# Turning a paged cache's rotary rows during the projection, and preparing the output projection within the last cache chunk

## The chip, the cores and the metric
One core of a Trainium2 chip. The metric is device time in microseconds of one execution: the median of three runs, and beside it one execution taken by the hardware profiler, from which all rows come.

## The reference
One inference step of a decoder layer: 1024 prompt tokens and 8 x 4 sample tokens, of which each sample sequence has 8192 earlier positions in a paged cache. All is float32.

```python
z = rmsnorm(x, norm1_g) @ w_in                      # 1056 rows, 1024 -> 4800 columns
z_q, z_kv, z_kr, z_u, z_v, z_ga, z_gb = split(z)
# sample attention: for each page of 128 positions, with m, l, acc carried
ck, kr = cache_ckv[pages], cache_krope[pages]       # 256 and 64 columns a position
s = (q_lat . ck + q_rope . kr) * ATTN_SCALE
p = exp(s - m_new);  l = l * alpha + sum(p);  acc = acc * alpha + p . ck
# both kinds of token
attn = (acc / l) . w_uv
v = rmsnorm(gelu(z_v), sgu_norm_g)
merged = sigmoid(z_ga) * attn + sigmoid(z_gb) * gelu(z_u) * (w_s v + b_s)
x2 = x + merged @ w_o
# then a mixture of 64 experts (two of each token), and a last rmsnorm
```

## The kernel before
One program, its engines' instruction streams written out by hand with semaphores between them. It has stages, at whose ends (`stage_end`) all four compute engines drain and wait for each other:

- **Projection** (to 596.0 us). Ten column blocks of w_in, each over 9 token tiles (8 of 128 rows and one of 32), `z_tile` at line 795 and 800. The last eight blocks are 512 wide: ScalarE applies gelu or sigmoid from a PSUM bank (two alternate) into one of two staging buffers `zst` (line 1393), SP stores it to the DRAM tensor `z_act` (line 627, the small tile 630). Numbered through these eight blocks the tiles are 0 to 71 here. ScalarE takes a tile when the store of the tile two before has landed, TensorE starts one when the tile two before is taken. In the first 36 of these tiles small units for attention lie between (lines 831 to 940). SP also loads the next block of w_in (2 MB, line 619) at each block's start.
- **Prompt attention** (596.7 to 941.5).
- **Cache attention** of the sample tokens (941.6 to 1274), 32 chunks of 16 pages' parts (2048 positions), four chunks to a sequence. GpSimd gathers a chunk's latent rows (2 MB, line 1625) and rotary rows (0.5 MB, line 1626) into one of four buffers once `weigh` of the chunk four before is done. TensorE turns it with `turn` (line 1007): 10 units of four 128x128 transposes, 8 of latent rows and 2 of rotary rows, over five PSUM banks; ScalarE copies the even units out (line 1410), VectorE the odd ones (line 1895). `score` (line 1016) multiplies queries and keys, VectorE takes the maximum (1907 to 1909), ScalarE exponentiates (1423), `turn_probs` (1023) turns the result, ScalarE copies it (1427), `weigh` (1032) multiplies by the latent rows. TensorE's order within a chunk is: six units of the next chunk, turned probabilities, four units, weigh, scores of the next chunk.
- **Output projection, norm and router** (1274 to 1480), nine token tiles: ScalarE's `v_stat` (1439, 1441), VectorE's `v_norm` (1968, 1970), TensorE's `mix` (1106), VectorE's `merge` (1976 to 1983) with GpSimd's `gate_attn` (1645), TensorE's `turn_merged` (1113) and `out_product` (1123). Ahead of them the eight sequences' partial sums are brought together: `merged_max`, `merged_sum`, `scale_parts`, `sum_parts`, `turn_latent`, `latent`, `values`.
- **Experts** (1480 to 2028), paced by the loads of 64 x 3 MB weights, and the **end** (to 2066).

The units of the cache stage and the copies that free their banks:

```python
turn_units = [("c", 0, 0), ("c", 0, 1), ("r", 0, 0), ("c", 1, 0), ("c", 1, 1),
              ("c", 2, 0), ("c", 2, 1), ("r", 1, 0), ("c", 3, 0), ("c", 3, 1)]
nc.scalar.copy(turned_at(u), bank(u % 5)).then_inc(kt_in[0], 1)
copy(turned_at(u), bank(u % 5)).then_inc(kt_in[1], 1)
```

## Time and profile before
| | us |
|---|---|
| median of 3 runs (2057.76 to 2064.58) | 2059.59 |
| profiled execution, its own time | 2068.19 |
| its span, first to last instruction | 2066.4 |
| TensorE busy (matmuls) | 1892.8 |
| VectorE, ScalarE, GpSimd busy | 594.6, 443.1, 274.8 |
| bytes moved by DMA | 400.28 MB, 194 GB/s over the span |

A timeline row gives start, duration, engine, line, operation, output<-input and the number of instructions; in brackets the idle time before it and what ended it. Matmuls are pipelined, so rows of TensorE overlap a little. A float32 matmul with both operands as values counts as two instructions, a transpose as one. PE is TensorE, DVE VectorE, ACT ScalarE, POOL GpSimd, SP the engine that only issues transfers.

### The profile page before, as it was taken

To read this page: it belongs to the slowest core of one execution; us is meant where nothing else is said; L and a number is where in the kernel's file an instruction comes from. 1 tells how busy PE (TensorE), PEld (TensorE's weight loads), DVE (VectorE), ACT (ScalarE), POOL (GpSimd) and SP (SyncE) were. 2 spreads that over 40 slices of the span, in tenths; PEclk is the share of its full clock that TensorE was granted. 3 is DMA by queue.
4 is the path that set the end of the run, shared out by engine and by line. 5 is a ranking of instruction groups with operands and counts; after the bars stand their busy time and mean duration, and the time that the engine had idled before them with its cause. 6 is when DMAs were issued, how large, how long until landed. Compare 5 with 4: busy or idle time off the path is not lost. (4 is left out here: it accounts for less than half of the span.)

```text
span 2066.4 us, 27202 instructions
## 1 busy us (share of the span) xinstructions
PE 1892.8 (92%) x10878; PEld 1122.3 (54%) x10878; DVE 594.6 (29%) x1362; ACT 443.1 (21%) x934; POOL 274.8 (13%) x420
## 2 busy tenths in 40 slices
PE   7999999999999999988999997999498888988884
PEld 5644444444445656755666664565365555555551
DVE  3110000000003334334555555566412211111116
ACT  3211111100013333222444443222111101111103
POOL 1021111000000000002222220122411211111100
PEclk9999999999999999998999998999699899999997
DMA  8212220222110000005777775435589999999986
GB/s 250 82 72 73 78 73 31 78 78 78 58 53 1 1 1 1 1 0 224 286 269 280 274 271 217 178 131 181 197 347 420 420 418 412 418 403 402 409 334 253
DMA packets 91425, 400.28 MB, mean 194 GB/s; under 512 B 22656, under 2 KB 28256, under 8 KB 60544
## 3 DMA queue, kind: packets, MB, share of 16 engines
q1 hardware_dynamic: 71040, 297.50, 36.9%
q0 software_dynamic: 20160, 101.24, 13.0%
q8 instruction: 68, 1.11, 0.2%
q14 instruction: 29, 0.24, 0.0%
q10 hardware_dynamic: 128, 0.20, 0.0%
HBM read 372.44 MB, written 46.88 MB: 203 GB/s over the span
## 5 line engine op out<-in xcount | busy, mean ns | idle before, releaser
L795 PE MATMUL psum<-arena 128*128 128x512 f32 (+1 forms) x1280 | 526.1, 566 | 0.0
L795 PEld LDWEIGHTS psum<-arena 128*128 128x128 f32 x1280 | 238.9, 189 | 259.2 <-issue 234.7
L1224 PE MATMUL psum<-arena 128*64 128x256 f32 (+1 forms) x2048 | 286.4, 414 | 66.2 <-DMA arena<-in_w_up_dram 65.7
L1224 PEld LDWEIGHTS psum<-arena 128*64 128x64 f32 (+1 forms) x2048 | 204.8, 156 | 137.9 <-issue 82.2
L1839 DVE COPY arena<-psum 128x512 f32<-128x512 f32 (+5 forms) x52 | 27.8, 545 | 522.2 <-PE psum L863 226.4
L1007 PEld LDWEIGHTS psum<-arena 128*128 128x128 f32 x1280 | 142.2, 142 | 29.3 <-issue 26.0
L1007 PE MATMUL psum<-arena 128*128 128x128 f32 x1280 | 153.8, 276 | 2.4 <-DVEq L1887 2.4
L1243 PE MATMUL psum<-arena 128*64 128x512 f32 (+1 forms) x512 | 131.3, 595 | 0.7 <-DVE arena L2153 0.7
L1393 ACT ACTIVATE arena<-psum 128x512 f32<-128x512 f32 (+1 forms) x72 | 40.5, 562 | 411.8 <-PE psum L795 401.0
L1410 ACT COPY arena<-psum 128x512 f32<-128x512 f32 x160 | 90.5, 587 | 176.5 <-PE psum L1007 176.5
L1895 DVE COPY arena<-psum 128x512 f32<-128x512 f32 x160 | 109.8, 692 | 36.3 <-PE psum L1007 33.7
L1123 PE MATMUL psum<-arena 128*128 128x512 f32 x256 | 111.6, 593 | 1.2 <-ACT arena L1445 1.2
L2149 DVE TENSOR_TENSOR arena<-arena,psum 128x256 f32<-128x256 f32 x36 | 15.2, 422 | 323.1 <-ACT arena L1507 323.1
L1706 POOL DMA_INDIRECT y_rows<-arena x36 | 40.7, 1131 | 413.5 <-DVE arena L2158 409.9
L1016 PE MATMUL psum<-arena 128*32 128x512 f32 (+1 forms) x768 | 92.6, 595 | 0.9 <-DVE arena L1895 0.9
L1507 ACT ACTIVATE arena<-psum 128x256 f32<-128x256 f32 x36 | 13.8, 384 | 338.9 <-PE psum L1224 338.9
L1243 PEld LDWEIGHTS psum<-arena 128*64 128x64 f32 (+1 forms) x512 | 45.1, 142 | 66.6 <-issue 63.6
L1123 PEld LDWEIGHTS psum<-arena 128*128 128x128 f32 x256 | 47.7, 189 | 59.5 <-issue 59.3
L889 PE MATMUL psum<-arena 128*128 128x512 f32 (+3 forms) x192 | 75.2, 515 | 3.0 <-ACT arena L1337 3.0
L1620 POOL COPY arena<-arena 128x1 uint32 (+1 forms) x32 | 5.9, 184 | 533.1 <-PEq L560 337.9
L915 PE MATMUL psum<-arena 128*128 128x128 f32 x576 | 73.4, 281 | 3.2 <-ACT arena L1365 1.5
L915 PEld LDWEIGHTS psum<-arena 128*128 128x128 f32 x576 | 69.9, 195 | 11.5 <-issue 6.2
(304 smaller groups left out, 1941.2 us busy)
## 6 DMA issues: line engine op xcount, KB each, us to landing
arena<-in_w_gate_dram SPq DMA_DIRECT2D x64, 1024.0 KB, 12.0
arena<-in_w_up_dram SPq DMA_DIRECT2D x64, 1024.0 KB, 20.6
arena<-in_w_down_dram SPq DMA_DIRECT2D x64, 1024.0 KB, 22.0
arena<-in_w_in_dram SPq DMA_DIRECT2D x8, 2048.0 KB, 7.9
z_act<-arena SPq DMA_DIRECT2D x64, 256.0 KB
arena<-z_act SPq DMA_DIRECT2D x8, 2048.0 KB, 10.4
arena<-in_x_prompt_dram SPq DMA_DIRECT2D x16, 512.0 KB, 4.8
arena<-y_rows SPq DMA_DIRECT2D x8, 1024.0 KB, 9.9
```

Source lines behind the costliest of these rows:

```text
L795: last = mm(out[:, 0:w], xn_t[:, k, t * P:t * P + P], w_blk[n % 2][:, k, 0:w], start=(k == 0), stop=(k == KD - 1))
L889: mm(outs[h], q_pair[p % 2][:, h, t * P:t * P + P], kv_pair[p % 2][:, h, c0:c0 + w], start=True, stop=False)
L915: last = mm(out[:, DV * h:DV * h + DV], prob_t[h][:, j, :], v_pair[p % 2][:, j, DV * h:DV * h + DV], start=(j == 0), stop=(j == t))
L1007: last = tr(bank(u % 5)[:, P * kk:P * kk + P], src, ident)
L1016: last = mm(bank(5)[RS * j:RS * j + RS, :], q_now[:, c, :] if c < 2 else qr_now[half, :], ck_t[:, c, j, :] if c < 2 else kr_tt[half, j // ...
L1123: last = mm(bank(4 + half), m_t[:, k, :], w_o_sb[:, k, 512 * half:512 * half + 512], start=(k == 0), stop=(k == KD - 1))
L1224: last = mm(bank(2 + u)[rows, DE * x:DE * x + DE], xg_t[u][:, k, rows], w_e[slot][x][:, k, :], start=(k == 0), stop=(k == KD - 1))
L1243: last = mm(bank(5 + half)[rows, :], h_t[:, f, rows], w_e[slot][2][:, f, 512 * half:512 * half + 512], start=(f == 0), stop=(f == 1))
L1393: A(zst[u][:, 0:w], bank(4 + u)[:, 0:w], func).then_inc(z_ev, 1)
L1410: nc.scalar.copy(turned_at(u), bank(u % 5)).then_inc(kt_in[0], 1)
L1706: pool.indirect_dma_start(y_rows, bass.IndirectOffsetOnAxis(ap=idx_row[s], axis=0), yo[s], None, bounds_check=last_slot, oob_is_err=False) ...
L1895: copy(turned_at(u), bank(u % 5)).then_inc(kt_in[1], 1)
```

## The change
Rotary rows: during the projection GpSimd gathers the rotary rows of all 32 chunks, VectorE turns them in blocks of 32x32, and SP stores them to a DRAM tensor `rope_turned`, two chunks behind each z store of tiles 42 to 57. In the cache stage SP loads each chunk's rows from there straight into the place of the keys; TensorE turns latent rows alone, 8 units over four banks, and the order of positions in a chunk changes with it. Tail: `w_o` is loaded in two halves after the last two weighings; `v_stat` of tiles 0 and 1 and GpSimd's gates of them stand ahead of the stage end; TensorE's first mix stands within `merged_max`, and the first output product is split around `sum_parts`.

```diff
+        pre = [attn_base + 5 * D]
+        kr_raw = [take(PG * DR, pre).rearrange("p (r n) -> p r n", r=PG) for _ in range(2)]
+        kr_b = [take(PG * DR, pre).rearrange("p (c m) -> p c m", c=2) for _ in range(2)]
+        rope_t = nc.dram_tensor("rope_turned", [NCH * P, PG * DR], F32, kind="Internal").ap()
...
-        turn_units = [("c", 0, 0), ("c", 0, 1), ("r", 0, 0), ("c", 1, 0), ("c", 1, 1),
-                      ("c", 2, 0), ("c", 2, 1), ("r", 1, 0), ("c", 3, 0), ("c", 3, 1)]
+        turn_units = [(j, c) for j in range(4) for c in range(2)]
...
+            def rope_store(n):
+                sp.wait_ge(rk_t, n + 1)
+                sp.dma_start(rope_t[P * n:P * n + P, :], kr_b[n % 2].rearrange("p c m -> p (c m)")).then_inc(rk_mv[n % 2], 16)
...
+                    for n in range(2):
+                        if FIRST_ROPE <= b * NT + t < FIRST_ROPE + NCH // 2:
+                            rope_store(2 * (b * NT + t - FIRST_ROPE) + n)
...
+            def rope_load(n):
+                if n >= 4:
+                    sp.wait_ge(c_s, n - 3)
+                sp.wait_ge(rk_mv[n % 2], 16 * PRE + 32 * (n // 2))
+                keys = rope_t[P * n:P * n + P, :].rearrange("(a f) (c m) -> c f a m", a=4, c=2)
+                for c in range(2):
+                    sp.dma_start(rope_home(n)[32 * c:32 * c + 32, :].rearrange("f (a m) -> f a m", a=4),
+                                 keys[c]).then_inc(rk_mv[n % 2], 16)
...
+            w_o_v = w_o[0].rearrange("(k p) n -> p k n", p=P)
+            for x in range(2):
+                sp.wait_ge(c_pv, NCH - 1 + x)
+                sp.dma_start(w_o_sb[:, 4 * x:4 * x + 4, :], w_o_v[:, 4 * x:4 * x + 4, :]).then_inc(wo_in, 16)
...
-            sp.dma_start(w_o_sb, w_o[0].rearrange("(k p) n -> p k n", p=P)).then_inc(wo_in, 16)
...
                     for kk in range(4):
...
-                        last = tr(bank(u % 5)[:, P * kk:P * kk + P], src, ident)
+                        last = tr(bank(u % 4)[:, P * kk:P * kk + P], ck[q][:, key_row(j, kk), P * c:P * c + P], ident)
...
+            def score(n, q, loads):
+                half = slice(DR * (q % 2), DR * (q % 2) + DR)
+                rope = rope_home(q).rearrange("p (a r k) -> p r a k", a=4, r=PG)
...
+                pe.wait_ge(rk_mv[q % 2], 16 * PRE + 32 * loads)
...
-                                  ck_t[:, c, j, :] if c < 2 else kr_tt[half, j // 2, :], start=(c == 0), stop=(c == 2))
+                                  ck_t[:, c, j, :] if c < 2 else rope[:, 4 * j:4 * j + 4], start=(c == 0), stop=(c == 2))
...
                 tr(bank(6)[0:NB, 0:P], m_all, ident).then_inc(n_pe, 1)
+                mix(0, 0)
...
             merged_max()
             merged_sum()
+            turn_merged(0, 0)
+            mix(1, 1)
+            pe.wait_ge(wo_in, 32)
+            out_product(0, halves=(0,))
             sum_parts()
-            mix(0, 0)
+            out_product(0, halves=(1,))
             turn_latent()
-            mix(1, 1)
-            turn_merged(0, 0)
-            pe.wait_ge(wo_in, 16)
-            out_product(0)
+            turn_merged(1, 1)
             values()
-            turn_merged(1, 1)
...
+            v_stat(0, 0, 1)
+            v_stat(1, 1, 1)
+            stage_end(act, 3)
...
+            pool.wait_ge(b_mm[0], groups_done(sched, ("G1", NTP))[0])
+            pool.wait_ge(b_mm[1], groups_done(sched, ("sR", 0))[1])
+            for n in range(NCH):
+                if n >= 2:
+                    pool.wait_ge(rk_t, n - 1)
+                off = bass.IndirectOffsetOnAxis(ap=page_int[:, n:n + 1].bitcast(U32), axis=0)
+                pool.indirect_dma_start(kr_raw[n % 2].rearrange("p r c -> p (r c)"), None, kr_g, off).then_inc(c_in[n % 2], 16)
...
-                pool.indirect_dma_start(kr[q].rearrange("p r c -> p (r c)"), None, kr_g, off).then_inc(c_in[q], 16)
...
+            for n in range(NCH):
+                dve.wait_ge(c_in[n % 2], 16 * (n // 2 + 1))
+                if n >= 2:
+                    dve.wait_ge(rk_mv[n % 2], 16 * (n // 2))
+                for c in range(2):
+                    last = V.transpose(kr_b[n % 2][:, c, :].rearrange("p (r k) -> p r k", r=PG),
+                                       kr_raw[n % 2][:, :, 32 * c:32 * c + 32])
+                last.then_inc(rk_t, 1)
...
             merged_max()
             merged_sum()
+            merge(0, 0)
+            v_norm(1, 1)
             scale_parts()
-            dve.wait_ge(uv_in, 32)
-            v_norm(0, 0)
-            v_norm(1, 1)
-            merge(0, 0)
-            latent()
             merge(1, 1)
             v_norm(2, 0)
             add_x(0, 0, 1)
+            latent()
```

The instruction rows at three places. First SP in the projection, from the load of a w_in block on (the tensor `z_act` is the z store, `rope_turned` the new one). Before:

```order
L627 DMA z_act<-arena 128x512 [waits z_taken] x8
L630 DMA z_act<-arena 4x32x128 [waits z_taken]
L619 DMA arena<-in_w_in_dram 128x8x512 [waits z_summed]
L627 DMA z_act<-arena 128x512 [waits z_taken] x8
L630 DMA z_act<-arena 4x32x128 [waits z_taken]
```

And of the change, from the same load on:

```order
L636 DMA arena<-in_w_in_dram 128x8x512 [waits z_summed]
L644 DMA z_act<-arena 128x512 [waits z_taken] x7
L631 DMA rope_turned<-arena 128x1024 [waits rope_blocks_turned] x2
L644 DMA z_act<-arena 128x512 [waits z_taken]
L631 DMA rope_turned<-arena 128x1024 [waits rope_blocks_turned] x2
L647 DMA z_act<-arena 4x32x128 [waits z_taken]
L631 DMA rope_turned<-arena 128x1024 [waits rope_blocks_turned] x2
L636 DMA arena<-in_w_in_dram 128x8x512 [waits z_summed]
```

Each z store from the seventh of this block on has two waiting stores behind it, and the next z store and the next weight block stand behind those.

Second TensorE in the last chunks of the cache stage (L1007 and L1042 are `turn`, L1023 and L1060 turned probabilities, L1032 and L1069 `weigh`, L1016 and L1053 `score`). Before:

```order
L1007 MATMUL psum<-arena 128x128 x24
L1023 MATMUL psum<-arena 128x128 x4
L1007 MATMUL psum<-arena 128x128 x16
L1032 MATMUL psum<-arena 32x256 x16
L1016 MATMUL psum<-arena 32x512 x12
```

And of the change:

```order
L1042 MATMUL psum<-arena 128x128 x24
L1060 MATMUL psum<-arena 128x128 x4
L1042 MATMUL psum<-arena 128x128 x8
L1069 MATMUL psum<-arena 32x256 x16
L1053 MATMUL psum<-arena 32x512 x12
```

The group behind the turned probabilities has 8 turns where it had 16; the rest stands as it did.

Third TensorE from the stage end to the second tile's output product (L1065, L1067 and L1102, L1105 are the maximum's turns, L1106 and L1144 `mix`, L1113 and L1151 `turn_merged`, L1123 and L1161 `out_product`, L1077 and L1115 `sum_parts`). Before:

```order
L1065 MATMUL psum<-arena 8x128
L1067 MATMUL psum<-arena 128x8
L1071 MATMUL psum<-arena 128x8
L1077 MATMUL psum<-arena 32x256 x8
L1106 MATMUL psum<-arena 128x128 x8
L1085 MATMUL psum<-arena 128x128 x4
L1106 MATMUL psum<-arena 128x128 x8
L1113 MATMUL psum<-arena 128x128 x8
L1123 MATMUL psum<-arena 128x512 x16
```

And of the change:

```order
L1102 MATMUL psum<-arena 8x128
L1144 MATMUL psum<-arena 128x128 x8
L1105 MATMUL psum<-arena 128x8
L1109 MATMUL psum<-arena 128x8
L1151 MATMUL psum<-arena 128x128 x8
L1144 MATMUL psum<-arena 128x128 x8
L1161 MATMUL psum<-arena 128x512 x8
L1115 MATMUL psum<-arena 32x256 x8
L1161 MATMUL psum<-arena 128x512 x8
```

The first mix now stands between the two turns of the maximum, and both mixes and half of the product stand ahead of the sums.

## Rows read from the trace of the kernel before
**Rows 1.** Windows by stage: start:end, length, busy of each engine, PEclk, DMA share, GB/s

```profile
105.40:596.70 491.30, 490.64 (x1692) 224.47 (x1684) 19.80 (x44) 57.16 (x115) 47.85 (x108) 1.00 0.19 68
425.00:482.00 57.00, 57.00 (x193) 25.76 (x192) 0.00 (x0) 4.94 (x10) 0.00 (x0) 1.00 0.21 75
...
941.60:960.00 18.40, 12.18 (x74) 6.68 (x75) 6.54 (x13) 0.41 (x1) 8.60 (x12) 0.55 0.94 372
960.00:1260.00 300.00, 299.12 (x3102) 202.39 (x3101) 162.12 (x346) 130.39 (x283) 58.49 (x84) 0.99 0.72 273
```

**Rows 2.** Timeline of one chunk of the cache stage, 1103 to 1115 us

```profile
1103.36 2.84 PE L1007 MATMUL psum<-arena 128*128 128x128 f32 x24
...
1104.53 1.52 DVE L1895 COPY arena<-psum 128x512 f32<-128x512 f32 x2
...
1106.03 0.60 PE L1023 MATMUL psum<-arena 128*128 128x128 f32 x4
...
1106.47 1.91 PE L1007 MATMUL psum<-arena 128*128 128x128 f32 x16
1106.67 0.59 ACT L1427 COPY arena<-psum 128x512 f32<-128x512 f32 x1
...
1108.31 1.94 PE L1032 MATMUL psum<-arena 128*32 128x256 f32 x32
...
1112.89 2.84 PE L1007 MATMUL psum<-arena 128*128 128x128 f32 x24
...
1114.50 1.96 DVE L1895 COPY arena<-psum 128x512 f32<-128x512 f32 x3
```

**Rows 3.** Groups by line: plain turns and turns that read every eighth element

```profile
L1007 PE MATMUL psum<-arena 128*128 128x128 f32 x1280 | 153.8, 276 | 2.4 <-DVEq L1887 2.4
...
L1212 PE MATMUL psum<-arena 128*128 128x128 f32 x288 | 42.2, 291 | 6.1 <-DMA arena<-xt_rows,arena 6.1
```

**Rows 4.** Timeline: the first chunk's turns and scores

```profile
959.60 6.60 PE L1007 MATMUL psum<-arena 128*128 128x128 f32 x40 [2.43 <-DVEq L1887]
...
967.07 2.92 PE L1016 MATMUL psum<-arena 128*32 128x512 f32 x24 [0.88 <-DVE arena L1895]
```

**Rows 5.** Projection: z stores of tiles 37 to 42; the small tile behind tile 61

```profile
L627 SPq DMA_DIRECT2D z_act<-arena x6: 319/320/320, 381.6 to 416.6; - x6
...
536.97 1.96 PE L800 MATMUL psum<-arena 128*32 128x128 f32 x64
```

**Rows 6.** Issues of transfers (median us to landing) and a group by line

```profile
arena<-xt_rows,arena POOLq DMA_INDIRECT x3, 4.2
...
arena<-xt_rows,arena POOLq DMA_INDIRECT x36, 9.6
...
out_dram<-arena SPq DMA_DIRECT2D x8, 512.0 KB, 4.0
...
L2202 DVE SCALAR_TENSOR_TENSOR arena<-arena 128x1024 f32<-128x1024 f32 (+1 forms) x6 | 7.7, 1284 | 0.2
```

**Rows 7.** Timeline, last weighing to the second tile's output product

```profile
1269.44 3.64 PE L1032 MATMUL psum<-arena 128*32 128x256 f32 x32 [0.68 <-ACT arena L1427]
...
1274.25 4.65 POOL L1645 TENSOR_TENSOR arena<-arena 128x1024 f32<-128x1024 f32 x2 [36.69 <-DVEq L560]
...
1275.02 1.65 DVE L1940 COPY arena<-arena 8x128 f32<-8x128 f32 x1
...
1278.55 1.28 ACT L1441 ACT_TABLE_LOAD   x1
...
1284.16 3.79 PE L1106 MATMUL psum<-arena 128*128 128x128 f32 x16
...
1290.29 2.02 PE L1106 MATMUL psum<-arena 128*128 128x128 f32 x16 [1.80 <-DVE arena L1976]
...
1315.54 13.91 PE L1123 MATMUL psum<-arena 128*128 128x512 f32 x32
```

More of the change, by code:

```diff
@@ L339, in build @@
         ck = [take(PG * KVL, o).rearrange("p (r n) -> p r n", r=PG) for _ in range(4)]
-        kr = [take(PG * DR, o).rearrange("p (r n) -> p r n", r=PG) for _ in range(4)]
+        kr_t2 = [take(PG * P, o) for _ in range(2)]
         ck_t = take(2 * 4 * 512, o).rearrange("p (c j n) -> p c j n", c=2, j=4)
-        kr_tt = take(2 * 512, o).rearrange("p (g n) -> p g n", g=2)
         early = [gains_base]
@@ L374, in build, with normed_rows @@
         stat5 = [take(4, o) for _ in range(2)]
+        def normed_rows(n):
+            return attn[:, 0, :] if n == 0 else xo[n % 2]
         assert o[0] <= z0_base
@@ L456, in build @@
         c_tr = sem("cache_turned")
+        rk_t, rk_mv = sem("rope_blocks_turned"), [sem(f"rope_rows_moved{i}") for i in range(2)]
         kt_in = [sem("turned_by_act"), sem("turned_by_dve")]
@@ L651, in x_again @@
                 sp.dma_start(xr[t % 2][0:rows_of(t), :], xp[t * P:t * P + P, :] if t < NTP else xs).then_inc(xr_in[t % 2], 16)
+            for n in range(2, NCH):
+                rope_load(n)
             for t in range(2):
@@ L1120, in out_product @@
                 if r == P:
-                    for half in range(2):
+                    for half in halves:
                         for k in range(KD):
@@ L1129, in out_product @@
                                       start=(k == 0), stop=(k == KD - 1))
-                last.then_inc(y_mm, 1)
+                if 1 in halves:
+                    last.then_inc(y_mm, 1)
             def turn_normed(n, s, r=P):
@@ L1135, in turn_normed @@
                 for k in range(KD):
-                    last = tr(bank(6, 2)[:, P * k:P * k + r], xo[s][0:r, P * k:P * k + P], ident[0:r, 0:r])
+                    last = tr(bank(6, 2)[:, P * k:P * k + r], normed_rows(n)[0:r, P * k:P * k + P], ident[0:r, 0:r])
                 last.then_inc(ot_mm, 1)
@@ L1409, in turned @@
                     act.wait_ge(c_tr, NU * n + u + 1)
-                    nc.scalar.copy(turned_at(u), bank(u % 5)).then_inc(kt_in[0], 1)
+                    nc.scalar.copy(turned_at(u), bank(u % 4)).then_inc(kt_in[0], 1)
             act.wait_ge(n_dve, 3)
@@ L1428, in batch @@
                     if more:
-                        turned(n + 1, (6, 8))
+                        turned(n + 1, (6,))
             with act.Fori(0, NB - 1) as i:
@@ L1894, in turned @@
                     dve.wait_ge(c_tr, NU * n + u + 1)
-                    copy(turned_at(u), bank(u % 5)).then_inc(kt_in[1], 1)
+                    copy(turned_at(u), bank(u % 4)).then_inc(kt_in[1], 1)
             turned(0, range(1, NU, 2))
```

85 lines of the change are left out of this document (45 added, 40 removed).

## The prediction
> **What bounds the kernel now.** I read the windows by stage first [rows 1]: in the projection TensorE is busy in all but 0.7 us of 491.3 and the DMA share is 0.19; in the cache stage it is busy in 299.1 of 300.0 us with the DMA share at 0.72. Both stages are paced by TensorE at the full clock, so work taken off TensorE in the cache stage is time, and work added elsewhere in the projection is free until it makes TensorE wait. Then I read one chunk of the cache stage in the timeline [rows 2]: from one first turning group (1103.36) to the next (1112.89) are 9.53 us with no idle time on TensorE, made of 24 turns, 4 turned probabilities, 16 turns, the weighing and the scores. The reader is to see that VectorE and ScalarE copy beside this and end before they are needed.
>
> **Cache stage, 32 chunks.** Eight of the 40 turns of a chunk go. The 24 take 1106.03 - 1103.36 = 2.67 us, the 16 take 1108.31 - 1106.47 = 1.84 us [rows 2]: 0.11 us each, 0.90 us for eight. What is late next? There are four banks now instead of five, so the fifth and sixth unit wait for the first and second copy. The fifth is due 1.78 us after the start, ScalarE's copy ends at 1.3. The sixth is due at 2.22; VectorE's first copy is ready at 1104.53 - 1103.36 + 0.76 (half of the row of two) = 1.93 in three chunks of four, and in the fourth, where the next batch's queries are copied first, at 1114.50 - 1112.89 + 0.65 = 2.26, with a signal of about 0.15 behind it: 0.2 us once in four chunks, 0.05 on the mean. The weighing needs the copied probabilities at 3.90 (1106.67 + 0.59), TensorE arrives after 36 turns at about 4.0: no wait, but only 0.1 us in hand. So the period becomes 9.53 - 0.90 + 0.05 = 8.68 and 31 chunks give **-26.3 us**. The rope part of the scores now reads its moving operand in runs of 32 with a stride. Turns that read every eighth element take a mean of 291 ns against 276 ns of the plain ones [rows 3], and these means hold their first waits too; I cost it at nothing, at most 4 x 0.015 x 2 = 0.12 us a chunk, 4 us in all. The first chunk, turned before the loop, loses 8 of 40 turns as well: 6.60 us and the wait for the last copy until 967.07 [rows 4] shorten by 8 x 0.11: **-0.9 us**.
> The loads that replace the turned rows move the same 0.5 MB a chunk from SP's queue; they may start four chunks ahead, a cover of some 30 us. All traffic, 2.62 MB a chunk, asks for 2.62/8.68 = 302 GB/s where the stage's first stretch shows 372 at a share of 0.94 [rows 1]. Hidden; a floor of 7.0 us a chunk is what it would cost if TensorE were quicker still.
>
> **Projection: gather, turn, store.** VectorE turns 64 blocks of 128x512. No such row exists; half of a 128x1024 pass (1284 ns [rows 6]) is 0.64, so 41 us, all in a stretch where VectorE is idle (0.00 us busy in 57 [rows 1]). The bounds are 0.5 and 1.3 us each. Price by itself: nothing. What can cost is SP: two stores, each waiting for its turned block, stand behind each z store of tiles 42 to 57, and while SP waits for a block the next z store waits too, then ScalarE for its staging buffer, then TensorE for its bank. Tile 42 is stored at 416.6, tile 61 ends at 536.97 [rows 5]. The z store behind the last pair belongs to tile 58; it must have landed (some 4.0 us as an output store [rows 6]) and tile 60 be taken (0.6) before tile 62 starts. So the second store of the last pair may be issued up to 532.4, that of the first at 417.5: 15 cycles of **7.66 us** are free, and each 0.1 us more costs 1.5 us.
> What is a cycle? Two buffers of each kind, so per pair: two turns 1.3, signals 0.3, then gather and store of 0.5 MB each. Alone a gather takes 4.2 us to landing [rows 6]. Beside it now runs its store, and 75 GB/s of z and weights [rows 1] leave 304 of the 379 GB/s that the cache stage shows per full share (273/0.72): 1.05 MB need 3.45 us where 0.52 MB at 379 need 1.38. That makes 4.2 - 1.38 + 3.45 = 6.27 and a cycle of 7.87: 15 x 0.21 = **+3 us**. From below: 1.3 + 0.3 + 4.2 = 5.8, raised by the bytes to 2.1/0.304 = 6.9, still free: 0. From above: a gather among the experts' weights takes 9.6 us [rows 6], a cycle 11.2, 53 us. I take 3, since here some 1 MB is in flight beside a gather, nearer to the first.
> The page DMA: Bandwidth & Descriptors (section Anatomy of one DMA) of the Trainium skill puts a transfer at about 2.0 us plus its bytes at 436 GB/s, an estimate of 3.2 us for 0.5 MB; by it the cycle would be 6.9 us, the term 0 and the time 2033. The 4.2 us row is longer, and it decides here; no stall is part of case 5 below.
>
> **From the last chunk to the output projection.** Before, 42.5 us lie between the end of the last weighing (1269.44 + 3.64 = 1273.08) and the start of the second tile's output product (1315.54) [rows 7]. Taken away: GpSimd's two gates leave this stretch. Its first (4.65 us for two, from 1274.25) stands over VectorE's copy of 8x128 in 1.65 us and goes, 1.4 us; a second short operation loses as much. W_o is loaded earlier, but nobody waited for it. Added to the chain: TensorE's first mix now stands between the two turns of the maximum, so the chain gains v's norm (1.5) and the mix, 3.79 us at the 1.2 GHz level, which TensorE has here behind its idle time (the second mix, behind continuous work, took 2.02); ScalarE's tables change twice more (1.28 each; the one before the weights' exponential is waited for). Step by step: 1.1 stage end, 0.5 + 0.5 maximum, 1.6 norm, 3.8 mix, 0.5 turn, 1.7 table and exponential, 0.5 product, 4.7 merge (to 1288), 1.9 turn, 3.8 second mix, 6.9 half product, 1.0 sums, 6.9 half product, then 6.7 of latent, turns, values and mix before the second product at about 1315.4. **0**, from -4 (the clock back at 2.4 GHz before the second mix, 1.8, and before the turn, 0.9, and a short tail) to +4 (half of the first half product at 1.2 GHz). The loop behind it, the experts and the end are the same work, and a shift passes through.
>
> **Sum.** -26.3 - 0.9 + 3 + 0 = -24.2 us. The profiled execution took 2068.2 us (span 2066.4), 8.6 above the median of the runs, 2059.59; I take the difference off both: profile 2044, median **2035.4, say 2036**. A measurement of this kernel can tell about 0.3% (6 us) from no change.
>
> **Rivals.** (1) The free cycle is exceeded clearly, 8.3 to 9.1 us: TensorE stalls 10 to 22 us at the end of the stores, 2043 to 2055. For it: the bytes of the stretch, some 40 MB, need 105 us at 379 GB/s of the 115 available, and two weight blocks of 2 MB go ahead of stores in SP's queue. Against: the buffers alternate, and 21% of the DMA share is all that is used there today. One way into it: VectorE's copy in rows 7 took 1.65 us beside a GpSimd operation; if the turns and GpSimd's gathers held each other up like that, a gather would start up to 1.3 us later, a cycle of 9.2, a stall of 23 and 2055, and I give that 0.04 of the 0.17. The Trainium skill, SBUF — State Buffer, section Who interferes with whom, has such an exclusive lock between the two engines, for VectorE's two-input operations and two-port modes; a turn has one input, so this way stands or falls with its mode. (2) The slower side: one mechanism, the same loop at 9.9 us or more, from which the stall (33 us) outweighs the 27 gained and the time passes 2066; at 9.6 + 1.6 = 11.2 us it would be 2085. It decides at 9.5 us, where nothing is left. For it only the 9.6 us gathers, which ran at 388 GB/s of other traffic. 0.08. (3) The cache stage does not follow TensorE: the new loads or the 0.1 us in hand set a period of 9.2, and 16 of the 26 us are lost: 2052. For it the 302 GB/s and four banks, against it the covers above. 0.07. (4) The change does not shorten the way to the first output product but lengthens it by 4 or more: inside the range, no case of its own. (5) All goes well, no stall and -4 there: 2029. 0.10.
>
> **Chances.** The forecast case (2031 to 2043) has 0.58. The range 2027 to 2057 takes in cases 1, 3 and 5 and leaves out the slower one and a tail. Faster by over 0.3% (under 2053.4): 0.58 + 0.10 + most of 1 and half of 3, 0.83. Within: 0.08. Slower: 0.09.
>
> **What would show it.** Right: turns x1024, chunks 8.7 us apart, TensorE idle under 8 us in the projection and all of it after 500 us, SP's rope stores ending near 535, second output product about 42 us after the last weighing. Wrong: chunk distance above 9, a projection longer by over 10 us, or TensorE waiting for rope rows before the scores.

## The result, and the profile after

The changed kernel takes 2054.29 us (median of 20 runs, 2043.21 to 2064.2) where the kernel before takes 2061.97 (20 runs): a ratio of 0.9961, 95% interval 0.9949 to 0.9973, or 8 us less. I had said 24. The cache stage gave its 25 us; the projection, where I had put +3, took 18 of them back.

The profiled executions differ by more, 2051.51 against 2068.19, and 3 to 7 us of that are an accident of the two executions, told below with a second trace of the kernel before.

**The cache stage did what it should.** First the groups by line of the changed kernel, then its timeline at the first chunk and at the second (start, duration, engine, line, operation, in brackets the idle time before and its end).

```profile
L1042 PE MATMUL psum<-arena 128*128 128x128 f32 x1024 | 128.2, 279 | 3.3 <-DVEq L1944 2.4
...
L1910 DVE STREAM_TRANSPOSE arena<-arena 128x512 f32<-128x512 f32 x64 | 41.6, 691 | 122.7 <-DMA arena<-in_cache_krope_dram,arena 67.8
```

```profile
974.52 6.57 PE L1042 MATMUL psum<-arena 128*128 128x128 f32 x32 [2.43 <-DVEq L1944]
982.07 2.94 PE L1053 MATMUL psum<-arena 128*32 128x512 f32 x24 [0.98 <-DVE arena L1952]
984.94 2.84 PE L1042 MATMUL psum<-arena 128*128 128x128 f32 x24
...
987.62 0.60 PE L1060 MATMUL psum<-arena 128*128 128x128 f32 x4
988.06 1.04 PE L1042 MATMUL psum<-arena 128*128 128x128 f32 x8
989.02 1.94 PE L1069 MATMUL psum<-arena 128*32 128x256 f32 x32
990.78 2.91 PE L1053 MATMUL psum<-arena 128*32 128x512 f32 x24
993.63 0.33 PE L1042 MATMUL psum<-arena 128*128 128x128 f32 x1
```

The turns are 1024 and no longer 1280 [rows 3], a chunk is 8.69 us from turn to turn (984.94 to 993.63) and was 9.53 [rows 2]. The start of the 31st loop turn stands at 1246.68, so 30 periods take 261.74 us, 8.72 each; before, from 969.92 to 1255.85, they took 285.93, 9.53 each. The scores, 2.91 us, are no slower with their strided operand (2.92 [rows 4]). The first chunk won nothing here: 32 turns took 6.57 us as 40 had taken 6.60 [rows 4], because TensorE, after its idle time, was at 1.2 GHz for most of them (a granted clock of 0.55 from 974.5 to 981.1; 0.68 over the 40 turns before); in a second trace of each kernel the first chunk is 0.6 us shorter.

**The projection did not.** Windows of the changed kernel (start:end, length, busy time of each engine, granted clock, DMA share, GB/s): the whole projection, the stretch of the rope stores, its second half, and the 6 us behind each of TensorE's two waits. The granted clock, third from the end, is a share of 2.4 GHz.

```profile
105.40:614.60 509.20, 494.94 (x1684) 225.78 (x1683) 61.26 (x106) 57.09 (x115) 78.03 (x140) 0.99 0.37 131
...
416.00:546.00 130.00, 116.39 (x380) 52.09 (x379) 38.77 (x60) 9.80 (x18) 26.24 (x28) 0.95 0.85 300
...
485.00:546.00 61.00, 50.86 (x108) 22.04 (x109) 18.47 (x29) 4.24 (x8) 12.18 (x13) 0.89 0.86 303
...
486.00:492.00 6.00, 6.00 (x12) 2.34 (x11) 1.57 (x3) 0.28 (x1) 1.56 (x2) 0.76 0.95 341
...
524.00:530.00 6.00, 5.44 (x7) 2.34 (x8) 2.55 (x4) 1.10 (x2) 1.87 (x2) 0.51 0.57 198
```

Then its timeline, pieces of TensorE, SP's queue, ScalarE and GpSimd around the longest wait, one engine after the other:

```profile
485.52 29.42 PE L834 MATMUL psum<-arena 128*128 128x512 f32 x64 [3.99 <-ACT arena L1432]
524.56 20.93 PE L834 MATMUL psum<-arena 128*128 128x512 f32 x42 [9.62 <-ACT arena L1432]
...
611.99 1.96 PE L839 MATMUL psum<-arena 128*32 128x128 f32 x64
...
504.07 4.84 SPq L631 DMA_DIRECT2D rope_turned<-arena  x2
508.96 1.19 SPq L636 DMA_DIRECT2D arena<-in_w_in_dram  x1
510.19 1.27 SPq L644 DMA_DIRECT2D z_act<-arena  x1
511.78 5.75 SPq L631 DMA_DIRECT2D rope_turned<-arena  x2
517.57 0.47 SPq L644 DMA_DIRECT2D z_act<-arena  x1
...
506.09 0.60 ACT L1432 ACTIVATE arena<-psum 128x512 f32<-128x512 f32 x1 [7.45 <-DMA z_act<-arena]
523.91 0.60 ACT L1432 ACTIVATE arena<-psum 128x512 f32<-128x512 f32 x1 [17.23 <-DMA z_act<-arena]
...
508.84 0.94 POOL L1652 DMA_INDIRECT arena<-in_cache_krope_dram,arena  x1 [3.58 <-DVE arena L1910]
512.02 0.94 POOL L1652 DMA_INDIRECT arena<-in_cache_krope_dram,arena  x1 [2.25 <-DVE arena L1910]
517.45 0.94 POOL L1652 DMA_INDIRECT arena<-in_cache_krope_dram,arena  x1 [4.49 <-DVE arena L1910]
527.70 0.94 POOL L1652 DMA_INDIRECT arena<-in_cache_krope_dram,arena  x1 [9.32 <-DVE arena L1910]
```

The projection's last product ends at 611.99 + 1.96 = 613.95; it ended at 596.04 in the kernel before (its last small tile ran from 594.08 for 1.96 us, one column block behind that of [rows 5]). Of the 17.9 us, 13.6 are TensorE's two waits, and 4.3 are busy time (530.4 against 526.1 us for the same matmuls): after each wait TensorE runs at 1.2 GHz for a while, with a granted clock of 0.76 over 486 to 492 us and 0.51 over 524 to 530, and 1.00 in the next 6 us or more. (Four kernels below without a wait, and a second trace of the kernel before, are busy for 526.5 to 527.4 us, so 3 of the 4.3 us are sure.) Follow the long wait backwards: TensorE waits for ScalarE, ScalarE waited 17.23 us for a z store, that store was issued at 510.19, late because SP had stood before two rope stores (504.07 to 508.91), and directly behind the 2 MB load of w_in that SP had issued at 508.96; it landed after 13.7 us (ScalarE goes on at 523.91). The last four rows show the same loop on GpSimd: a gather reuses the buffer of the last but one, so the distance to be read is from one to the next but one, 508.84 to 517.45 = 8.6, 512.02 to 527.70 = 15.7 us.

**The way to the output projection** (timeline of the changed kernel; the first tile's output product comes in two halves, the second tile's behind them):

```profile
1266.96 3.66 PE L1144 MATMUL psum<-arena 128*128 128x128 f32 x16 [2.12 <-DVE arena L2028]
...
1277.41 1.97 PE L1151 MATMUL psum<-arena 128*128 128x128 f32 x8 [4.20 <-DVE arena L2041]
1279.17 2.72 PE L1144 MATMUL psum<-arena 128*128 128x128 f32 x16
1281.73 7.04 PE L1161 MATMUL psum<-arena 128*128 128x512 f32 x16
...
1289.69 7.14 PE L1161 MATMUL psum<-arena 128*128 128x512 f32 x16
...
1302.88 13.91 PE L1161 MATMUL psum<-arena 128*128 128x512 f32 x32
```

The two halves of the first tile's output product start at 1281.73 and 1289.69, the second tile's at 1302.88, 39.4 us behind the last weighing's end (1263.44) and 42.5 before [rows 7]. In the second traces the two are nearer, 41.1 and 41.6. The first mix takes 3.66 us at the low clock, as foreseen, the second 2.72.

### The profile page after: what moved, and what is told of

Same layout as the page of the kernel before. It is cut to its first block and busy times, and to the rows that moved or that the text cites. A ratio compares the mean times of both kernels' runs of the same rounds, so it can differ in the third digit from the quotient of the medians.

```text
span 2049.7 us, 26767 instructions
## 1 busy us (share of the span) xinstructions
PE 1866.2 (91%) x10622; PEld 1096.0 (53%) x10622; DVE 612.4 (30%) x1394; ACT 426.8 (21%) x904; POOL 274.4 (13%) x420
## 5 line engine op out<-in xcount | busy, mean ns | idle before, releaser
L834 PE MATMUL psum<-arena 128*128 128x512 f32 (+1 forms) x1280 | 530.4, 570 | 13.6 <-ACT arena L1432 13.6
L834 PEld LDWEIGHTS psum<-arena 128*128 128x128 f32 x1280 | 240.4, 191 | 275.8 <-issue 240.9
L1042 PEld LDWEIGHTS psum<-arena 128*128 128x128 f32 x1024 | 114.9, 143 | 32.4 <-issue 26.6
L1042 PE MATMUL psum<-arena 128*128 128x128 f32 x1024 | 128.2, 279 | 3.3 <-DVEq L1944 2.4
L1161 PE MATMUL psum<-arena 128*128 128x512 f32 x256 | 111.6, 593 | 0.0
L1449 ACT COPY arena<-psum 128x512 f32<-128x512 f32 x128 | 71.8, 587 | 169.1 <-PE psum L1042 169.1
L1952 DVE COPY arena<-psum 128x512 f32<-128x512 f32 x128 | 87.8, 691 | 32.6 <-PE psum L1042 29.3
L1053 PE MATMUL psum<-arena 128*32 128x512 f32 (+1 forms) x768 | 93.3, 598 | 1.0 <-DVE arena L1952 1.0
L1161 PEld LDWEIGHTS psum<-arena 128*128 128x128 f32 x256 | 47.6, 189 | 57.8 <-issue 57.7
L1910 DVE STREAM_TRANSPOSE arena<-arena 128x512 f32<-128x512 f32 x64 | 41.6, 691 | 122.7 <-DMA arena<-in_cache_krope_dram,arena 67.8
L954 PE MATMUL psum<-arena 128*128 128x128 f32 x576 | 72.3, 278 | 3.2 <-ACT arena L1404 1.5
## 6 DMA issues: line engine op xcount, KB each, us to landing
arena<-rope_turned SPq DMA_DIRECT2D x64, 256.0 KB, 11.4
arena<-z_act SPq DMA_DIRECT2D x8, 2048.0 KB, 10.2
```

The source lines that it names most:

```text
L834: last = mm(out[:, 0:w], xn_t[:, k, t * P:t * P + P], w_blk[n % 2][:, k, 0:w], start=(k == 0), stop=(k == KD - 1))
L954: last = mm(out[:, DV * h:DV * h + DV], prob_t[h][:, j, :], v_pair[p % 2][:, j, DV * h:DV * h + DV], start=(j == 0), stop=(j == t))
L1042: last = tr(bank(u % 4)[:, P * kk:P * kk + P], ck[q][:, key_row(j, kk), P * c:P * c + P], ident)
L1053: last = mm(bank(5)[RS * j:RS * j + RS, :], q_now[:, c, :] if c < 2 else qr_now[half, :], ck_t[:, c, j, :] if c < 2 else rope[:, 4 * j:4 * ...
L1161: last = mm(bank(4 + half), m_t[:, k, :], w_o_sb[:, k, 512 * half:512 * half + 512], start=(k == 0), stop=(k == KD - 1))
L1449: nc.scalar.copy(turned_at(u), bank(u % 4)).then_inc(kt_in[0], 1)
```

## The experiments

Idle time is TensorE's in the projection; "end" is the end of the projection's last product, 596.04 us in the kernel before.

| run | median us | ratio to before, 95% | end us | idle us |
|---|---|---|---|---|
| the change | 2054.29 | 0.9961 (0.9949 to 0.9973) | 613.95 | 13.6 |
| e1_again | 2050.91 | 0.995 (0.9931 to 0.9969) | 614.5 | 14.4 |
| e2_spread | 2035.32 | 0.9868 (0.9845 to 0.9891) | 597.2 | 0 |
| e3_poolstore | 2037.32 | 0.9872 (0.9848 to 0.9895) | 597.6 | 0 |
| e4_rope_only | 2052.9 | 0.9957 (0.9938 to 0.9976) | 615.6 | 13.6 |
| e5_tail_only | 2058.88 | 0.9978 (0.9962 to 0.9993) | 597.3 | 0 |
| e6_turns_twice | 2061.42 | 0.999 (0.9972 to 1.0009) | 623.5 | 20.5 |
| e7_w_in_from_act | 2046.13 | 0.9922 (0.9895 to 0.9948) | 608.5 | 9.7 |
| e8_first46 | 2045.75 | 0.9917 (0.9888 to 0.9947) | 611.4 | 10.2 |
| e9_small_w_in | (other work) | | 606.2 | 5.8 |
| e10_spread_late_q | 2032.02 | 0.9862 (0.9835 to 0.989) | 596.3 | 0 |
| e11_before_again | 2057.27 (one run) | | 596.9 | 0 |
| e12_stagger | 2050.65 | 0.994 (0.9918 to 0.9962) | 613.2 | 13.0 |

**e1_again**: no edit.

> The changed kernel once more, for a second trace of it. Theory T (the loop of gather, turn and store with two buffers, behind which SP keeps the z stores, takes 8.6 us a pair and not 7.66): the projection ends 12 to 20 us later than before again (13.6 us of it as idle time of TensorE before L834 and some 4 at a lower granted clock), the long cycles of 10 us and more stand again where the 2 MB loads of w_in are issued (435 and 509 us), and the time is 0.994 to 0.998 of the kernel before. Rival V (the stall of the first trace was one execution's accident): under 5 us of idle time in the projection this time.

The stall is no accident: 14.4 us of idle time in four waits, the longest (9.00 us, until 526.16) again behind the w_in load, and the same end. Rival V is out.

**e2_spread**: one store a tile.

```
-FIRST_ROPE = 42
+FIRST_ROPE = 38
...
-                    for n in range(2):
-                        if FIRST_ROPE <= b * NT + t < FIRST_ROPE + NCH // 2:
-                            rope_store(2 * (b * NT + t - FIRST_ROPE) + n)
+                    if FIRST_ROPE <= b * NT + t < FIRST_ROPE + NCH:
+                        rope_store(b * NT + t - FIRST_ROPE)
```

> One rope store behind each z store of tiles 38 to 69 in place of two behind each of tiles 42 to 57; everything else as in the changed kernel. A cycle of the two buffers now has two tiles, 14.6 us, in place of 7.3. Theory T: no store waits long enough to hold a z store, TensorE's idle time in the projection falls to under 2 us, the projection ends within 2 us of the kernel before, and the time is 15 to 20 us under the changed kernel, some 2036 (ratio 0.987 to 0.989). Rival W (the traffic or VectorE's turns beside the projection slow TensorE whatever SP does): at least 8 us of the 18 stay. Rival C (the cache stage's -24 was not worth its size): projection mended, but the time under 8 us below the changed kernel.

Theory T holds: no idle time, an end at 597.2, 2035.32 us. The same gathers, turns and stores are there and the same bytes; what is gone is that SP stands before unready blocks long enough to hold up a z store. The groups by line of this kernel show both sides: TensorE's row has no wait left, while VectorE waits more than in the changed kernel (154.9 us against 122.7), since it now waits for stores that SP issues late, which costs nobody.

```profile
L833 PE MATMUL psum<-arena 128*128 128x512 f32 (+1 forms) x1280 | 527.3, 567 | 0.0
...
L1909 DVE STREAM_TRANSPOSE arena<-arena 128x512 f32<-128x512 f32 x64 | 41.7, 691 | 154.9 <-DMA rope_turned<-arena 143.0 <-DMA arena<-in_cache_krope_dram,arena 11.9
```

**e3_poolstore**: the stores from GpSimd's queue (here the line that issues them; SP's two places of them are taken out, and the semaphores go with the stores).

```
             for n in range(NCH):
                 if n >= 2:
                     pool.wait_ge(rk_t, n - 1)
+                    rope_store(n - 2)
```

> The rope stores are issued from GpSimd's queue behind its own wait for the turned block, ahead of the gather that reuses the buffer; SP issues none and its z stores wait for nobody. The loop of gather, turn and store stays as tight, it begins at 382 us instead of at 409. Theory T (the harm is SP's order of waiting, not the traffic): TensorE idle under 1 us in the projection, projection ends as in the kernel before, time 15 to 20 us under the changed kernel; the loop runs at 7.5 to 9 us a pair and ends near 520 us without anybody waiting for it. Rival W (traffic): idle time or a late weight block of more than 5 us remains, since the same bytes move in the same time or less.

No idle time, end at 597.6, 2037.32 us. Here the loop runs on its own, and its windows say how fast it can be:

```profile
388.00:524.00 136.00, 136.00 (x436) 61.24 (x435) 40.56 (x63) 11.90 (x21) 46.77 (x61) 1.00 0.89 307
```

Its first block is turned at 388.42 and its last at 523.93, 31 blocks in 135.5 us: **8.74 us a pair with nobody in its way**, two loads of w_in included, and TensorE busy in all 136.00 us at the full clock beside 307 GB/s. So neither the traffic nor VectorE's or GpSimd's work slows TensorE; SP's place in the loop does. Each of its w_in loads shows too: next-but-one distances of the gathers are 7.0 to 9.7 us, and 12.3 to 12.7 right behind the loads at 427.22 and 484.34.

**e4_rope_only** (the tail's lines put back as before; below TensorE's part of them) and **e5_tail_only** (only these lines changed, the rope rows as before).

```
                 tr(bank(6)[0:NB, 0:P], m_all, ident).then_inc(n_pe, 1)
-                mix(0, 0)
...
             merged_sum()
+            sum_parts()
+            mix(0, 0)
+            turn_latent()
+            mix(1, 1)
             turn_merged(0, 0)
-            mix(1, 1)
-            pe.wait_ge(wo_in, 32)
-            out_product(0, halves=(0,))
-            sum_parts()
-            out_product(0, halves=(1,))
-            turn_latent()
+            pe.wait_ge(wo_in, 16)
+            out_product(0)
+            values()
             turn_merged(1, 1)
-            values()
```

> The part of the change on rope rows alone, the way from the last chunk to the output projection as in the kernel before. Theory (by the two traces: projection +18, cache stage -24 to -26, the tail's own part -3): between the last weighing and the second output product 42 to 43 us as before, the time 2 to 5 us above the changed kernel, ratio 0.997 to 0.999. My prediction's own term for the tail was 0, by which this kernel and the changed one would be equal within 1 us.

> The kernel before with the second part of the change alone (the first output tiles prepared within the last chunk, W_o loaded earlier); the rope rows as before. By my prediction's term, which the kernel with the rope part alone has borne out so far (2052.9 against 2050.9 and 2054.3 of the whole change), the tail is worth 0: ratio 0.999 to 1.001. Rival (the two first traces, 42.5 against 39.4 us from the last weighing to the second output product, are to be believed): -3 us, ratio 0.998 to 0.9988, and the stretch from the start of the last chunk's turns to the second output product is 3 us shorter than in a trace of a kernel with the old tail.

Alone the tail gives 3.4 us between medians (ratio 0.9978, interval 0.9962 to 0.9993); taken out of the whole change it gives 2.0 (2052.9 against 2050.91 on the same chip), within both intervals. In the traces the stretch from the last chunk's turns to the second output product is, with 40 turns a chunk, 55.4 us in e5_tail_only against 59.7 and 57.9 in the two traces of the kernel before; with 32 turns a chunk it is 55.7 in e4_rope_only and 55.3 to 56.2 with the new tail, so no shorter. The part is worth between 0 and 4 us, 2 to 3 by the times, inside my bounds and nearer to the rival's 3 than to my 0. More can't be told with these runs. What e4 settles is that the stall belongs to the rope part alone.

**e6_turns_twice**: each block is turned twice.

```
-                for c in range(2):
-                    last = V.transpose(...)
+                for again in range(2):
+                    for c in range(2):
+                        last = V.transpose(...)
+                    if again == 0:
+                        step(last)
```

> VectorE turns every block twice in the projection (2.6 us a block in place of 1.3, with one wait between, and the same result); all transfers as in the changed kernel. Theory S (one buffer's cycle is a chain: gather to landing, turn, next gather): each of the 15 pairs takes 1.3 to 1.4 us more, 8.6 becomes 9.9 to 10, the projection ends another 17 to 21 us later, and the time is 17 to 21 us above the changed kernel, about 2071. Rival B (the loop is held by the bytes, 0.85 of the DMA share at 300 GB/s): VectorE's longer turn is covered, under 6 us more. This also prices my prediction's slower rival: a cycle of 9.9 us and over.

Neither. The end moves by 9.5 us, 0.6 us a cycle where 1.3 were added, and the time by 7 to 10. So about half of a longer turn shows and half is hidden; that it hides behind transfers that are late anyway is the likely reading, the loop a chain in part and held by transfers in part. It also shows what a slower loop costs, a kernel like the one before (0.999), near the edge of my slower rival. But its trace holds something else too, in the cache stage, which the edit doesn't touch:

```profile
1168.25 4.25 PE L1053 MATMUL psum<-arena 128*32 128x512 f32 x24 [4.73 <-DMA arena<-rope_turned]
```

TensorE waited 4.73 us for a rope row before the scores, in a period of 15.1 us where its neighbours have 8.7; the 30 periods took 267.9 us and not 261.7. The slowest rope load of this trace landed after 31.1 us. How many of the 12 executions had such a wait isn't known, so the end of the projection, and not the time, prices the slower loop.

**e7_w_in_from_act**: the two loads from ScalarE's queue.

```
+W_ON_ACT = (5, 6)
...
-                    sp.wait_ge(z_mm, NT * 2 + NT * b)
-                    sp.dma_start(w_blk[1 - b % 2], w_in_v[...]).then_inc(w_loaded[1 - b % 2], 16)
+                    if b in W_ON_ACT:
+                        pass
...
                     A(zst[u][:, 0:w], bank(4 + u)[:, 0:w], func).then_inc(z_ev, 1)
+                    b = (m + 1) // NT
+                    if (m + 1) % NT == 0 and b in W_ON_ACT:
+                        act.dma_start(w_blk[1 - b % 2], w_in_v[...]).then_inc(w_loaded[1 - b % 2], 16)
```

> The two 2 MB loads of w_in that fall among the rope stores are issued from ScalarE's queue as soon as their buffer is free (about 427 and 484 us), in place of SP's, where they came at 435 and 509 behind blocked stores and ahead of z stores. Rival Q (the loads' place in SP's ring stretches the cycles): idle time of TensorE in the projection falls from 14 to under 7 us and the time by 6 to 9. Theory T (the bytes, not the ring: 2.1 MB of load take 6 us of all engines at 345 GB/s wherever they are queued): idle time 10 to 15 us, time within 3 us of the changed kernel.

Neither theory holds as a whole: the time (2046.13) falls by 5 to 8 us, about Rival Q's 6, the idle time only to 9.7. The second load went out at 491.39 (ScalarE was itself held until then) in place of 508.96. The wait at 524 is gone and another stands at 505.93: a z store that SP had issued at 494.88, beside the load, landed after 10.4 us (3.5 to 6.6 in e9_small_w_in below), and the gather beside it came late too (VectorE waited 7.01 us for it). So a load slows its neighbours from another queue as well:

```profile
483.94 7.12 PE L838 MATMUL psum<-arena 128*128 128x512 f32 x16 [1.95 <-ACT arena L1436]
491.70 7.15 PE L838 MATMUL psum<-arena 128*128 128x512 f32 x16 [0.64 <-ACT arena L1436]
505.93 14.61 PE L838 MATMUL psum<-arena 128*128 128x512 f32 x29 [7.08 <-ACT arena L1436]
...
504.48 1.31 DVE L1917 STREAM_TRANSPOSE arena<-arena 128x512 f32<-128x512 f32 x2 [7.01 <-DMA arena<-in_cache_krope_dram,arena]
...
505.27 0.60 ACT L1436 ACTIVATE arena<-psum 128x512 f32<-128x512 f32 x1 [13.63 <-DMA z_act<-arena]
```

**e8_first46**: `FIRST_ROPE = 46`.

> The same two stores a tile behind tiles 46 to 61 in place of 42 to 57: one w_in load (tile 54) and one short sample tile (53, 1.9 us in place of 6.9) fall among them, where the first placing has two of each. Theory T: the free time of the 15 cycles grows by 5 us and the work in them shrinks by one load's 6 us of bytes, so the idle time falls from 14 to 3 to 6 us, the projection ends 4 to 8 us later than before, and the time is 8 to 12 us under the changed kernel. Rival (each cycle is 8.6 us whatever else is loaded): idle time 9 to 11 us, time under 6 us less.

The idle time is the rival's (10.2 us), and the end, 611.4, lies well outside the theory's 600 to 604; the median, 2045.75, is the theory's. The profiled execution was one of the slower ones (2051.26; its runs go from 2040.56 to 2059.35), so one trace doesn't size it. Only the direction stands.

**e9_small_w_in**: seven eighths of the two loads left out.

```
-                    sp.dma_start(w_blk[1 - b % 2], w_in_v[:, :, ...])
+                    ks = slice(0, 1) if b in (5, 6) else slice(0, KD)
+                    sp.dma_start(w_blk[1 - b % 2][:, ks], w_in_v[:, ks, ...])
```

> Left out: seven eighths of each of the two w_in loads that fall among the rope stores (256 KB in place of 2 MB; the products of those two column blocks use old weights). All else as in the changed kernel, the loads' places in SP's queue too. Theory T2 (steady cycles take 7.6 us, as my prediction's free 7.66; the 14 us of idle time come from the two loads, whose bytes hold gathers back and behind whose packets in SP's ring a z store lands late, and from the serial start of the loop): cycles of 7 to 8.5 us throughout after the third pair, idle time 0 to 4 us, no wait at 515 to 525 us, the projection ends 1 to 6 us later than before, the time 10 to 14 us under the changed kernel, about 2040. Rival S2 (the loop's own transfers make 8.6 us a pair): idle time still 9 us and more.

With other values in those columns the router sends other rows to other experts, and the whole time (2091 us) says nothing; I read the projection alone.

```profile
486.13 29.45 PE L835 MATMUL psum<-arena 128*128 128x512 f32 x64 [3.64 <-ACT arena L1433]
517.71 12.71 PE L835 MATMUL psum<-arena 128*128 128x512 f32 x25 [2.13 <-ACT arena L1433]
```

Two waits, 5.8 us, none of 9. The z store behind the second load, issued at 510.51 from the same place in the queue, landed after 6.6 us and not 13.7. The end is 606.2, 7.8 us earlier than with the whole loads. Between my two theories: the bytes of the two loads make nearly 8 of the 18 us, the loop without them, 8.2 us a cycle over the 15 (418.6 to 541.3), the other 10.

**e12_stagger**: the stores shifted by one block.

```
-                        if FIRST_ROPE <= b * NT + t < FIRST_ROPE + NCH // 2:
-                            rope_store(2 * (b * NT + t - FIRST_ROPE) + n)
+                        k = 2 * (b * NT + t - FIRST_ROPE) + 1 + n
+                        if 0 <= k < NCH:
+                            rope_store(k)
```

> The changed kernel with the same pairs of rope stores shifted by one block: the first store alone behind tile 41's z store, then two behind each of tiles 42 to 56 and one behind tile 57. The loop then starts with its two buffers out of phase, where the changed kernel starts with both waiting (first two-step distances of the gathers 12.4 and 10 us against 7.6 behind). Theory P (the in-phase start costs some 5 us of the 14 idle): first distances 8 to 10 us, idle time 7 to 10 us, projection end 4 to 6 us earlier, the time 4 to 6 us under the changed kernel. Rival (the start is covered by the slack of the first tiles; the bound is set later, by the w_in load of tile 54): idle time 12 to 15 us, time within 2 us.

The rival holds. The first distances fall to 9.3 to 10.8 us, and idle time (13.0), end (613.2) and time (2050.65) stay. With the loads in place, the start of the loop is not what is paid for.

**e10_spread_late_q** and **e11_before_again**: in the first, on e2_spread,

```
+                    first = 1
                     if q == 3 and more:
+                        turned(n + 1, (1,))
+                        first = 3
                         for c in range(2):
...
-                        turned(n + 1, range(1, NU, 2))
+                        turned(n + 1, range(first, NU, 2))
```

> e2_spread with one more edit: in the fourth chunk of a batch VectorE copies its first turned unit before it copies the next batch's queries, so that TensorE's sixth turning group does not wait. Theory: periods of 8.68 us without a long one, the 30 periods take 260.4 in place of 261.7 us (1 to 2 us less), the time 1 to 2 us under e2_spread, which the medians can hardly tell; the sizes of the first experiment are repeated: ratio 0.985 to 0.988. Rival: the scores now wait for the queries, and nothing is won.

The 30 periods are 260.5 us (965.95 to 1226.45) and 261.7 in e2_spread: 8.68 each, the wait of every fourth chunk is gone, 1.2 us. This is the fastest kernel, 2032.02 us, ratio 0.9862, 19 to 22 us under the changed one, though its interval overlaps with those of e2 and e3.

> The kernel before once more, for a second trace. The first was 2068 us, 6 above the median of its runs, with TensorE at 1.2 GHz for 28% of 866 to 896 us. Theory: this dip varies by execution and has nothing to do with the change; here the prompt attention takes 356 to 364 us, and an execution near 2060 shows 357 to 358. The last chunk to the second output product takes 58 to 60 us again if the tail's -3 is the change's.

Windows of 30 us in the prompt attention; first the first trace of the kernel before, then its second:

```profile
866.00:896.00 30.00, 27.86 (x132) 20.71 (x131) 8.24 (x34) 7.13 (x28) 0.00 (x0) 0.72 0.00 1
```

```profile
866.00:896.00 30.00, 27.53 (x164) 20.72 (x161) 10.35 (x39) 8.30 (x30) 0.00 (x0) 0.89 0.00 1
```

From the projection's end to the first turn of the cache stage the first trace takes 363.6 us, this one 356.7. The first trace of the changed kernel has 360.6 (0.83 in the same stretch of its own, 18 us later) and its second 356.7 (0.89). So the clock falls to 1.2 GHz here in each of these executions, for longer in some, whatever the kernel. A mean of 0.72 with levels of 1 and 0.5 is 56% of the window at the lower one, not the 28% of my expectation. The two second traces, alike in this, are the pair to compare: 2055.4 and 2042.7 us of span, -12.7, made of +17.7 in the projection, 0 in the prompt attention, -0.6 first chunk, -24.2 in 30 periods, -2.6 from the last chunk to the second output product (0.9 of it the last chunk's own eight turns), and -3.0 behind it, in the same work on both sides. Without that last difference it is -9.7, between the -8 and -11 of the medians.

## Why the prediction was wrong

It failed in one step, the cycle of gather, turn and store beside the projection: 7.87 us forecast, 8.6 measured, and so +18 us where I had +3. It had named the way of the loss, SP standing before unready blocks, and priced it too low: -24 was forecast, -8 measured. Point by point:

- **Cache stage, -26.3 and -0.9.** Measured -24.2 for 30 periods, so -25.0 for 31, and -0.6 at best for the first chunk. A turn taken out is worth (9.53 - 8.68)/8 = 0.106 us, near the 0.11. The sixth unit waits as described: 1.3 us in seven waits, 0.19 once in four chunks where I had 0.2, taken away in e10_spread_late_q. Sound, 1.6 us too much.
- **New rope loads hidden.** True of both traces of the changed kernel, where TensorE waited for no rope row, but with less in hand than I had reckoned. The DMA share in this stage went to 1.00 at 302 GB/s, the rate that I had worked out, where 0.72 stood for 273 [rows 1]: the 372 GB/s from which I took my floor of 7.0 us a chunk were not there to be had. The loads land after 11.4 us at the median but 29.9 at most (30.5 in the second trace), against my cover of some 30, and in e6_turns_twice one came too late. The rival with a period of 9.2 did not come.
- **Projection, +3: the step that failed.** It measured +17.9, as my rival 1 (8.3 to 9.1 us a cycle, 10 to 22 us, 2043 to 2055), to which I had given 0.17. From 417.5 to 546.5, the second stores of the first and last pair, 15 cycles took 129 us, **8.6 us each where 7.66 were free and 7.87 forecast**. My pricing of an excess held: 15 x 0.94 = 14.1 us, and 13.6 were measured as idle time. The term under it, the cycle, was mis-sized. Where it went wrong:
  - (a) I took one mean cycle from a gather's landing and the bytes, and most cycles are of that size or shorter, 6.7 to 8.6 us between the loads with a median of 7.6 (459.27 to 466.72 on GpSimd, for one). But I smeared two 2 MB loads over the stretch as 75 GB/s of "z and weights". They come in lumps: 10 to 15.7 us for a cycle beside one. e9 gives them 7.8 us of the 18. I had written "two weight blocks of 2 MB go ahead of stores in SP's queue" for the rival and put no price on it.
  - (b) With no slack left a lump is paid in full, since nothing behind it catches up; e3's cycles of 12.3 to 12.7 beside a load, some 4 us above the others for each of two loads, agree with e9's 7.8.
  - (c) A z store behind such a load lands after 13.7 us, after 6.6 with an eighth of the load's bytes (e9), and after 10.4 beside a load in another queue (e7). e7 changes the queue and issues the second load 17.6 us earlier, and wins 5.4 us of the end; which of the two does it, no run separates.
  - (d) I priced the wait but not the clock behind it: up to 4.3 us, a quarter of the damage.
  - (e) A full DMA share stood for 345 GB/s in e3's stretch (307 at 0.89) and not for the 379 of the cache stage.
- **VectorE turns, 0.64 us a block.** 0.65 (41.6 us for 64). That they and GpSimd's gathers would hold each other up is refuted: a pair of turns takes 1.31 us alone, and 1.31 in e3_poolstore at 390.97 and 399.87, where GpSimd's issue of a transfer stands over all but 0.4 us of it. The Trainium skill (SBUF — State Buffer, Who interferes with whom) puts that lock on VectorE's two-input operations and two-port modes; the trace agrees with a turn standing outside it, and the last section has two-input operations that did wait.
- **The page DMA: Bandwidth & Descriptors** of the Trainium skill (Anatomy of one DMA) gave an estimate of 3.2 us for a transfer of 0.5 MB and with it no stall. The gathers up to 470 us landed after 4.3 us at best, 6.1 at the median and 8.5 at most, in company of stores, z and weights. The measurement decides.
- **The tail, 0 (-4 to +4).** -2 to -3 by the times, 0 to -4 by the traces. The gates' 1.4 us and the mix at 1.2 GHz were as described; the clock was back sooner in the second mix (2.72 us, I had 3.8 with 1.8 as the better case).
- **The slower rival** was priced about right: e6_turns_twice has a cycle of 9.3 us and ends the projection 27.4 us later, 20.5 of them idle time, and runs at 0.999 of the kernel before.
- **Of the signs,** the projection longer by over 10 us came, the first wait ended at 485.52 and not behind 500 us, and the rope stores ended at 546 and not near 535.

What stays open: how the 10 us of delay that remain without the loads divide between transfers that are slow beside each other and the chain itself. e6 says that half of an added turn shows; no run here had a third buffer.

## What to carry to other kernels

When an in-order queue gets waits of its own, ask not whether the new work fits on average but how late one item may be before somebody behind it stands still, and count the lumps in that time: large loads, and the clock after a stall. A loop at 8.6 us against a budget of 7.66 lost 18 us of the 25 won; the same loop with a budget of two tiles a pair, or on a queue whose owner has nothing behind it, lost nothing in the projection, without moving one byte less. The same holds for loads that start ahead: compare the slowest landing, and not the median, with their cover. Where the budget comes out within a few per cent of the estimate, halve the load on it rather than refine the estimate.

## What the runs showed of the hardware that I had not expected

- 307 GB/s of transfers, 40.56 us of VectorE's turns and GpSimd's issues beside 136 us of matmuls did not slow TensorE at all (e3_poolstore, busy in 136.00 of 136.00 us at the full clock).
- A DMA share of 1.00 at 302 GB/s in the cache stage, with loads onto 32 partitions of 256 KB each, against 372 GB/s at 0.94 [rows 1] elsewhere: the share alone does not tell how many bytes are left to be had.
- The clock falls to 1.2 GHz within the prompt attention in both traces of either kernel, for 22 to 56% of the window shown (a mean clock of 0.89 and 0.72 with levels of 1 and 0.5), and its length varies between executions of the same kernel: 6.9 us between the two traces of the kernel before.
- A VectorE operation of 128x1 with two inputs, 0.16 us elsewhere, took 1.55 us under one of GpSimd's gates and ended with it (1249.09 and 1249.08); another, 0.21 elsewhere, took 1.80 under the next (1254.34 and 1254.32). In e5_tail_only two took 2.21. The changed kernel has these gates ahead of the stage end, so they now stand over the cache stage; TensorE waited 0.85 us behind the first (at 1249.93), a cost of the tail that the prediction lacks. In e4_rope_only, where the gates stand behind the stage end, no such operation is long.

```profile
1247.54 1.55 DVE L1965 TENSOR_TENSOR arena<-arena 128x1 f32<-128x1 f32 x1
...
1252.54 1.80 DVE L1975 SCALAR_TENSOR_TENSOR arena<-arena 128x1 f32<-128x1 f32 x1
...
1246.71 2.37 POOL L1691 TENSOR_TENSOR arena<-arena 128x1024 f32<-128x1024 f32 x1 [17.91 <-DMA arena<-z_act]
1251.94 2.38 POOL L1691 TENSOR_TENSOR arena<-arena 128x1024 f32<-128x1024 f32 x1 [2.86 <-DMA arena<-z_act]
```
